# Step sizes from one stacked weight, memory tokens loaded before the scan ends, the first sample step between two thirds of Z

## The diff under test

The step sizes' weights lie as 48 columns (16 hi, 16 of zero, 16 lo), so two products per piece (the tokens' hi and lo parts) take the place of three; the output rows 0 to 15 and 32 to 47 are added on VectorE later. ScalarE copies them out of the banks before stage R ends, and the output projection O0 starts with two blocks beside one another, not one. The memory tokens have a tile of their own, and their load is issued when TensorE has formed the last step's exponents, not at the end of K. The first sample step's first half stands between the second and last third of the first Z unit, and ScalarE takes its exponents before it copies Z out. Tiles are moved in SBUF to make room (left out here).

```diff
-D_BCAST, D_TURN = 10, 13
+D_BCAST, D_TURN = 13, 16
...
-            d_wh = sb(c, "d_wh", [P, NT * NH], F32R)
-            d_wl = sb(c, "d_wl", [P, NT * NH], F32R)
+            d_ws = sb(c, "d_ws", [P, NT, 48], F32R)
...
-            m_raw = vm[:].rearrange("p a (k m) -> p (a k) m", m=NM)
...
+                    m_raw = sb(cm, "m_raw", [P, NT, NM])
...
+            sp.wait_ge(k_seg, STEPS)
+            sp.dma_start(m_raw[:], A["memT"]).then_inc(m_in, 16)
             sp.wait_ge(k_hd, 2 * NC)
             sp.dma_start(O["h_prompt"], k_h[:]).then_inc(stored, 16)
             enter_after(sp, "K")
-            sp.dma_start(m_raw, A["memT"]).then_inc(m_in, 16)
...
-            project(J_DT, d_wh, d_wl, NH, lambda c: None)
+            for c in range(3):
+                for k in range(NT):
+                    for x in (xh, xl):
+                        last = mm(bank[0:48, 3 * (J_DT % 2) + c, 0:CW], d_ws[:, k, :], x[:, k, CW * c:CW * c + CW],
+                                  start=k == 0 and x is xh, stop=k == NT - 1 and x is xl)
+                last.then_inc(proj_ready, 1)
             leave_phase(pe)
...
-            out_project(0, U_ORG, 1, after_recurrence, ssd_prelude)
+            out_project(0, U_ORG, 2, after_recurrence, ssd_prelude)
...
-            project_unit(J_Z, U_Z, lambda c: pe.wait_ge(proj_evac, 3 * (NT + 1) + 3 * (XBC - 2) + c + 1))
...
                 if e == 1:
-                    pe.wait_ge(z0_evac, 3)
                     enter_after(pe, "C")
...
                 if e:
                     pe.wait_ge(k_yd, e)
+                else:
+                    pe.wait_ge(z0_evac, 3)
...
-            for e in range(STEPS):
+            project_unit(J_Z, U_Z, lambda c: pe.wait_ge(proj_evac, 3 * (NT + 1) + 3 * (XBC - 2) + c + 1),
+                         lambda i: before_scan(0) if i == 2 * NT - 1 else None)
+            for e in range(1, STEPS):
                 before_scan(e)
-                if e:
-                    finish_step(e - 1)
+                finish_step(e - 1)
...
-            fn(d_wh[:], d_w[:], ACT.Copy).then_inc(d_hi, 1)
+            dw = d_w[:].rearrange("p (k h) -> p k h", h=NH)
+            own.did(fn(d_ws[:, :, NH:2 * NH], dw, ACT.Copy, scale=0.0))
+            fn(d_ws[:, :, 0:NH], dw, ACT.Copy).then_inc(d_hi, 1)
...
+            for c in range(3):
+                act.wait_ge(proj_ready, 3 * J_DT + c + 1)
+                fn(d_raw[0:NH, CW * c:CW * c + CW], bank[0:NH, 3 * (J_DT % 2) + c, 0:CW], ACT.Copy)
+                fn(d_raw[32:48, CW * c:CW * c + CW], bank[32:48, 3 * (J_DT % 2) + c, 0:CW], ACT.Copy).then_inc(proj_evac, 1)
             end_phase(act, "R")
...
-                    for c in range(3):
-                        act.wait_ge(proj_ready, 3 * J_DT + c + 1)
-                        fn(d_ts[0:NH, CW * c:CW * c + CW], bank[0:NH, 3 * (J_DT % 2) + c, 0:CW], ACT.Identity,
-                           bias=d_hp[:, 0:1]).then_inc(proj_evac, 1)
+                    own.did(fn(d_ts[0:NH, :], d_raw[0:NH, :], ACT.Identity, bias=d_hp[:, 0:1]))
+                    fn(d_lw[:], d_raw[32:48, :], ACT.Copy).then_inc(d_exp, 1)
...
                 if e == 0:
+                    act.wait_ge(stored, 48)
+                if e == 1:
                     act.wait_ge(proj_ready, 3 * J_Z + 3)
...
-                    dve.wait_ge(proj_evac, 3 * NT + 3)
+                    dve.wait_ge(d_exp, 1)
+                    own.did(tt_(d_ts[0:NH, :], d_ts[0:NH, :], d_lw[:], ALU.add))
+                    own.settle()
                     softplus_begin(d_ts[0:NH, :], d_da[:])
```

More of the change, by code:

```diff
@@ L56 @@
 PARTS = 4
+M_ROOM = 48
 U_RG = 0
@@ L168, in hybrid_step @@
         cg = top.enter_context(ExitStack())
+        with ExitStack() as c:
+            d_raw = sb(c, "d_raw", [P, T])
         s_acs = sb(cg, "s_acs", [P, T], F32R)
@@ L219, in hybrid_step @@
         with ExitStack() as cs:
-            bc = sb(cs, "bc", [P, 4, T])
-            k_n = sb(cs, "k_n", [P, NG, 2, 4 * Q], F32R)
             with ExitStack() as c:
                 c_t = sb(c, "c_t", [P, PADW + 1])
-                k_nr = sb(c, "k_nr", [P, NG, 2, 4 * Q])
-                c_edge = sb(c, "c_edge", [P, XBC, 27])
                 c_y = sb(c, "c_y", [P, 2, PADW + 1])
-                c_xpad = sb(c, "c_xpad", [P, PADW + 1])
             k_h = sb(cs, "k_h", [P, D])
-            k_L = sb(cs, "k_L", [P, 2, HG, Q])
             k_EA = sb(cs, "k_EA", [P, 2, 4, Q])
             k_sk = sb(cs, "k_sk", [P, 2, 4, Q])
-            k_xs = sb(cs, "k_xs", [P, 2, HG, HD])
-            k_xd = sb(cs, "k_xd", [P, 2, HG, HD])
             k_bt = sb(cs, "k_bt", [P, 2, Q])
@@ L236, in hybrid_step @@
             e_bt = sb(cs, "e_bt", [ST, NG, NS])
+            k_n = sb(cs, "k_n", [P, NG, 2, 4 * Q], F32R)
+            bc = sb(cs, "bc", [P, 4, T])
+            with ExitStack() as c:
+                c_edge = sb(c, "c_edge", [P, XBC, 27])
+                c_xpad = sb(c, "c_xpad", [P, PADW + 1])
+                k_nr = sb(c, "k_nr", [P, NG, 2, 4 * Q])
+            k_L = sb(cs, "k_L", [P, 2, HG, Q])
+            k_xs = sb(cs, "k_xs", [P, 2, HG, HD])
+            k_xd = sb(cs, "k_xd", [P, 2, HG, HD])
             e_bm = sb(cs, "e_bm", [3 * ST, 2, NS], F32R)
@@ L255, in hybrid_step @@
                 z_ss = sb(c, "z_ss", [P, NG, T])
+                with ExitStack() as cm:
+                    m_room = sb(cm, "m_room", [P, M_ROOM])
+                    m_raw = sb(cm, "m_raw", [P, NT, NM])
                 z_sq = sb(c, "z_sq", [P, T])
@@ L1244, in _ @@
                 fn(r_xpad[:, cols], r_t[:, cols], ACT.Sqrt, scale=-0.25).then_inc(rg_root, 1)
+            act.wait_ge(dw_in, 96)
+            act.wait_ge(const_set, 3)
+            for c in range(3):
+                act.wait_ge(proj_ready, 3 * J_DT + c + 1)
+                fn(d_raw[0:NH, CW * c:CW * c + CW], bank[0:NH, 3 * (J_DT % 2) + c, 0:CW], ACT.Copy)
+                fn(d_raw[32:48, CW * c:CW * c + CW], bank[32:48, 3 * (J_DT % 2) + c, 0:CW], ACT.Copy).then_inc(proj_evac, 1)
             end_phase(act, "R")
@@ L1250, in ssd_prelude @@
                     act.wait_ge(d_zero, 1)
-                    act.wait_ge(dw_in, 96)
-                    for c in range(3):
-                        act.wait_ge(proj_ready, 3 * J_DT + c + 1)
-                        fn(d_ts[0:NH, CW * c:CW * c + CW], bank[0:NH, 3 * (J_DT % 2) + c, 0:CW], ACT.Identity,
-                           bias=d_hp[:, 0:1]).then_inc(proj_evac, 1)
+                    own.did(fn(d_ts[0:NH, :], d_raw[0:NH, :], ACT.Identity, bias=d_hp[:, 0:1]))
+                    fn(d_lw[:], d_raw[32:48, :], ACT.Copy).then_inc(d_exp, 1)
                 if q == 0:
@@ L1322, in _ @@
                         fn(z_0[:, CW * c:min(CW * c + CW, SEQ)], src, ACT.Copy).then_inc(z0_evac, 1)
-                    act.wait_ge(stored, 48)
                 if e >= 2:
@@ L1375, in _ @@
                         fn(m_h[:, h:h + 4, :], m_raw[:, h:h + 4, :], ACT.Copy).then_inc(m_hid, 1)
+                if k == 1:
+                    act.wait_ge(m_lod, 2)
                 if k == NT - 1:
@@ L1586, in _ @@
             dve.wait_ge(d_hi, 1)
-            tt_(d_wl[:], d_w[:], d_wh[:].bitcast(F32), ALU.subtract).then_inc(d_lo, 1)
+            tt_(d_ws[:, :, 2 * NH:3 * NH], d_w[:].rearrange("p (k h) -> p k h", h=NH), d_ws[:, :, 0:NH].bitcast(F32),
+                ALU.subtract).then_inc(d_lo, 1)
             dve.wait_ge(rpar_in, 48)
@@ L1666, in ssd_prelude @@
                     tt_(s_acs[32:48, :], d_acum[:], s_acs[0:NH, :].bitcast(F32), ALU.subtract).then_inc(d_low, 1)
-                    dve.wait_ge(d_exp, 1)
+                    dve.wait_ge(d_exp, 2)
                     dve.wait_ge(ident_in, 16)
```

## The computation

```python
proj = xf @ w_in                                    # all input columns
rg_x, rg_gate, ssd_xbc, ssd_z, ssd_dt, xa_q, xa_gate = split(proj)
rg_u = causal_conv(rg_x);  rg_out = rg_lru(rg_u) * silu(rg_gate)
xbc = silu(causal_conv(ssd_xbc));  s_x, s_b, s_c = split(xbc)
dt = softplus(ssd_dt + ssd_dt_bias)                 # 16 heads: the step sizes
s_y, ssd_h = ssd_chunked(s_x, dt, -exp(ssd_a_log), s_b, s_c, h0)   # chunks of 128
ssd_out = rms_norm((s_y + ssd_d * s_x) * silu(ssd_z)) * norm_g
mk, mv = mem @ w_mem_k, mem @ w_mem_v               # 256 memory tokens
xa_out = softmax(q @ mk.T / 16) @ mv * silu(xa_gate)
mix = concat(rg_out, ssd_out, xa_out) @ w_out
y = layer_norm(ALPHA * x + mix)
```

## The kernel as it stood

| | |
|---|---|
| median of 3 runs | 1212.53 us |
| profiled execution, its span | 1211.07 us, 1209.1 us |
| TensorE busy (matmuls) | 1176.1 us, 97% |
| VectorE, ScalarE, GpSimd busy | 579.3, 439.1, 347.7 us |
| chain that ended last | TensorE 86%, VectorE 5%, ScalarE 4%, issue 2%, GpSimd 2%, DMA 1% |
| mean granted clock of TensorE | 0.991 of full speed |

### Profiler output for the unedited kernel

One profiled execution on the slowest core, in us unless ns is written; L12 is line 12 of the kernel. 1 busy time (PEld: TensorE's weight loads), 2 busy tenths in 40 slices (PEclk: granted clock), 3 DMA queues, 4 the chain that ended last, 5 costly groups with the idle time before them and its releaser, 6 DMA issues.

```text
span 1209.1 us, 17868 instructions
## 1 busy us (share of the span) xinstructions
PE 1176.1 (97%) x7561; PEld 1106.3 (91%) x7561; DVE 579.3 (48%) x755; ACT 439.1 (36%) x719; POOL 347.7 (29%) x221
## 2 busy tenths in 40 slices
PE   7999999999999999999989999999999999999996
PEld 7999999799999999777789999999998889999995
DVE  6766666662156776667441566111003442444256
ACT  6556655542033222544352543111223332232124
POOL 1111211122121221577565551312210002124432
PEclk9999999999999999899999999999999999999998
DMA  7111110154321101121323324634101331435112
GB/s 272 57 40 44 46 51 18 33 169 132 118 81 36 53 18 41 42 99 71 128 99 105 109 81 161 201 103 175 42 12 38 130 145 60 152 140 173 41 55 89
DMA packets 43726, 110.71 MB, mean 92 GB/s; under 512 B 5584, under 2 KB 26208, under 8 KB 41216
## 3 DMA queue, kind: packets, MB, share of 16 engines
q1 hardware_dynamic: 26560, 87.93, 20.6%
q10 hardware_dynamic: 17088, 21.64, 5.9%
HBM read 89.32 MB, written 20.24 MB: 91 GB/s over the span
## 4 chain that ended last, share of the span: by engine, by line
PE 86%; DVE 5%; ACT 4%; issue 2%; POOL 2%; DMA 1%; ACTq 0%; POOLq 0%; DVEq 0%
PE bank L667 25%; PE bank L669 25%; PE bank L668 24%; PE bank L827 2%; PE bank L1049 2%; PE bank L1060 2%; POOL mix L618 2%; ACT k_sk L1329 1%; ACT k_L L1338 1%; DVE k_EA L1762 1%; DVE k_EA L1760 1%; PE bank L1037 1%; PE bank L1072 1%; ACT o_res L1498 1%; PE bank L1093 1%
## 5 line engine op out<-in xcount | busy, mean ns | idle before, releaser
L571 POOL TENSOR_TENSOR wlo<-wraw,whi 128x1024 fp32r<-128x1024 f32 x84 | 211.9, 2527 | 716.8 <-ACT whi L1141 716.8
L667 PE MATMUL bank<-xh,whi 128*128 128x352 f32 x1248 | 407.2, 326 | 10.6 <-DVE wlo L1558 8.4
L669 PE MATMUL bank<-xh,wlo 128*128 128x352 f32 x1248 | 401.4, 322 | 0.0
L668 PE MATMUL bank<-xl,whi 128*128 128x352 f32 x1248 | 401.3, 322 | 0.0
L667 PEld LDWEIGHTS bank<-xh,whi 128*128 128x128 f32 x1248 | 235.1, 188 | 16.8 <-DVE wlo L1558 8.4
L668 PEld LDWEIGHTS bank<-xl,whi 128*128 128x128 f32 x1248 | 235.5, 189 | 0.9
L669 PEld LDWEIGHTS bank<-xh,wlo 128*128 128x128 f32 x1248 | 235.0, 188 | 0.0
L667 PE MATMUL bank<-o_mh,whi 128*128 128x352 f32 (+2 forms) x456 | 148.5, 326 | 1.4 <-ACT z_ss L1362 0.7
L669 PE MATMUL bank<-o_mh,wlo 128*128 128x352 f32 (+2 forms) x456 | 147.6, 324 | 0.0
L668 PE MATMUL bank<-ml,whi 128*128 128x352 f32 (+2 forms) x456 | 147.0, 322 | 0.0
L1141 ACT ACTIVATE whi<-wraw 128x1024 fp32r<-128x1024 f32 x87 | 91.9, 1059 | 137.5 <-DVE o_part L1574 105.0
(11 more groups left out here) (277 smaller groups left out, 1713.8 us busy)
## 6 DMA issues: line engine op xcount, KB each, us to landing
wraw<-in_w_stream SPq DMA_DIRECT2D x92, 512.0 KB, 3.3
partial<-o_part ACTq DMA_DIRECT2D x48, 176.0 KB, 1.8
b_kv<-in_cache_k SPq DMA_DIRECT2D x8, 1024.0 KB, 4.9
b_kv<-in_cache_v SPq DMA_DIRECT2D x8, 1024.0 KB, 5.1
mix<-in_xT SPq DMA_DIRECT2D x8, 528.0 KB, 7.6
o_part<-in_xT ACTq DMA_DIRECT2D x24, 176.0 KB, 2.6
o_part<-partial ACTq DMA_DIRECT2D x24, 176.0 KB, 2.9
wraw<-in_h0T SPq DMA_DIRECT2D x8, 512.0 KB, 3.2
```

Of the source, the lines that this page charges most:

```text
L571: nc.gpsimd.tensor_tensor(lo_of(n), wraw[:, n % RAW, :], hi_of(n).bitcast(F32), ALU.subtract).then_inc(lo_done, 1)
L667: mm(out, lh, rh, start=first, stop=False)
L668: mm(out, lh, rl, start=False, stop=False)
L669: return mm(out, ll, rh, start=False, stop=last)
```

## On the chip

Faster: a run takes 0.88% less time than it did.

The changed kernel takes 1201.68 us (median of 4 runs, 1199.6 to 1202.7) against 1212.32 us (4 runs of the kernel before beside them): ratio 0.9912, 95% interval 0.9895 to 0.9929. That is 10.6 us faster. The profiled execution, from which the rows of the changed kernel come, was the fastest of the four (1199.6 us); the median lies 2.1 us above it.

What follows compares the result with a forecast made beforehand. TensorE, busy 97% of the span, was taken to bound the kernel. The terms 3.9 + 3.6 + 0.4 = 7.9 us off 1212.53 gave about 1204.7 us, 8 in 10 between 1202.3 and 1207.2.

Steps and rivals of the forecast that it cites:

- three causes: Step-size projection 3.9 us, hole before the memory keys 3.6 us, wait between the first sample steps 0.4 us.
- The step sizes: Step-size projection at the end of stage R: 24 fewer products at 0.164 us take 3.9 us off TensorE.
- VectorE's end of the recurrence: End of stage R: stays at 236.65 us; TensorE reaches the output projection about 4 us before VectorE is free.
- ScalarE's copies out of the banks: At the step-size projection: the copies fall into ScalarE's free time.
- Two output blocks beside one another: Output projection's start: one block would wait for the last four split tiles; two give twice the work per tile.
- The tokens: Memory keys after the scan: loading tokens some 7 us earlier saves TensorE's 3.6 us stand, less perhaps a little.
- The wait between the sample steps: First sample steps: the last Z third covers TensorE's 0.42 us wait, counted as 0.4 us.
- the wait at the fourth step: Two steps after the wait between the first sample steps: TensorE's 0.92 us wait stays.
- The clock in the first scan steps: First scan steps: granted clock is lower for some microseconds; a shift could give or take 2 us.
- The feared losses: Scan held up, split tiles late, lower clock longer: three losses of about 4 us give 1217 us; slower 0.01.

## Review

### Why the prediction was right in its three causes and too small in the sum

The gain of 10.6 us by medians (11.6 us between the two profiled executions) has no single cause. The largest part is the stretch of 4.58 us from one Z unit after the scan to the next (a Z unit is TensorE's products for one block of the gate z), which the earlier load of the memory tokens shortened. Beside it the traces show 3.84 us from the step sizes' projection, 2.00 us from a shorter stretch at half clock early in the scan, and 0.64 us from the first sample step's place; 0.54 us is spread over the rest.

Two sizes in my sum failed. I put the tokens' load at 3.6 us, the time that TensorE stands before the memory keys, where the stretch shortened by 4.58 us, since a chain over the other engines sets it. And I put the lower clock in the first scan steps at nothing, where the trace has 2.00 us. With both the sum is 3.9 + 4.6 + 0.4 + 2.0 = 10.9 us, against 10.6 measured; how much of the clock's part belongs to the change stays open.

**The step sizes: right.** I counted 24 products at 0.164 us, 3.9 us, and said that VectorE's end of the recurrence wouldn't bound them. The output projection starts 3.84 us earlier relative to the first product. With 24 products of zeros put back it started 3.77 us later again, and the kernel took 1206.12 us, not 1201.68 (its trace also lost 1.7 us at the end, to the clock). ScalarE's copies out of the banks fell into its free time, as I said: VectorE ends the recurrence at 236.56 us, before at 236.65, and begins the split tiles at 239.73, before at 239.82. A product with 48 output rows came 0.16 us behind the last, as one with 16 did, for 352 columns, though its weight load took 0.122 us and not 0.095. The Trainium skill ("TensorE: Matmul & The Clock Gate", section "Back-to-back issue gap") gives the gap of a single product by the streamed columns alone, N / 2.4 + 2.5 ns; an estimate by that page is 149 ns for 352 columns, a little under the measured 160. The section adds that in a row of weight loads and products both set the spacing; here the longer load didn't change it.

**Two output blocks beside one another: right, without a price of its own.** I wrote that one block alone would soon stand waiting for the split tiles (the lo parts that VectorE makes of the recurrence's output), and that two would cover that. With two there was no such wait. With one block put back TensorE waited 2.51 us at the fifth tile, and its products then ran at half the clock (1.2 GHz) for 3.4 us; the next stage came 4.35 us later, and the kernel took 1204.69 us, not 1201.68. In this kernel the shorter projection is a gain only together with work that TensorE can do in the time.

**The tokens: the place right, the term mis-sized.** I counted TensorE's hole (the time it stands) before the first memory keys, 3.6 us, less a little for the split weights of the next Z block. The stretch from Z unit to Z unit shortened by 4.58 us. TensorE wasn't what set it. From ScalarE's split of the tokens a chain runs over VectorE (the tokens' lo part, the first Z gate), ScalarE (the next weights' hi part) and GpSimd (their lo part) to the next Z unit, and it took 14.70 to 14.77 us in the traces of both kernels and of all six experiments, whether the hole before the keys was 3.58 us, 2.40, filled with products or not there. The stretch is the time to the split plus that chain: 8.30 + 14.73 = 23.03 before, 3.68 + 14.77 = 18.45 after. With the tokens loaded late again and 22 more products on TensorE, which left no hole, the stretch was only 0.26 us longer than with the hole left empty. So the term was the shift of the chain's start, 4.62 us. I had given it myself ("about 4 to 5 us before it starts now") and then counted the smaller number. The chain of the kernel before showed it too: through these 20 us it never touches TensorE. A second sign was there: after the change TensorE still waits 1.02 us at that Z unit, for the same GpSimd operation as in the 0.29 us wait before.

Two limits to that number. With the load put back to its late place, but into its new tile, the split began only 3.42 us later, since the load took 5.34 us and not 6.54; so 3.4 of the 4.62 us are shown to come from the earlier issue, and what made the load shorter stays open. And as whole kernels the term is smaller: the earlier load alone, without the two other parts, made the kernel 2.9 us faster (1.8 to 4.2), though its stretch shortened by 3.89 us, since 1.5 us went at the end, where the norm's last products ran at half clock.

Before, the keys' products ran at half clock behind the hole (TensorE's mean clock from Z unit to Z unit was 0.93); that cost nothing to speak of, since GpSimd came as late (14.70 us behind the split) with the keys at the full clock, when the changed kernel was run with the tokens loaded late.

**The wait between the sample steps: right.** I counted 0.4 us for the first sample step's place between two thirds of the first Z unit. With the step put back behind Z, the third step started 0.44 us later after that unit's start; between the traces of before and after it is 0.64 us. But the wait at the fourth step, which I said would stay, grew from 0.92 to 1.53 us: before, TensorE was at half clock ahead of it and came to it later (the fourth step started 6.37 us after the third, not 5.42).

**The clock in the first scan steps: named, not counted, and only partly explained.** I allowed 2 us either way and put none of it in the sum; the trace shows 2.00 us on the good side. Before, TensorE's clock is at half from 488.5 to 498.8 us, after from 488.7 to 492.1. But this stretch scatters: with the first sample step between the thirds of Z, third to fifth step of the scan took 13.11, 13.13, 13.13, 14.50 and 14.65 us; with it behind Z, 15.11, 15.12 and 14.49. The means are 1.2 us apart and the groups overlap, and the timed run with the step behind Z (1203.36 us) isn't apart from the changed kernel (1201.68) by their intervals. That the step's place shortens the stretch is possible; it isn't shown. The clock differs between executions of one kernel too: those of the kernel before have spans from 1208.0 us at a mean clock of 0.993 to 1210.7 at 0.990, those of the changed kernel from 1197.5 at 0.996 to 1200.6 at 0.994. The profiled execution of the changed kernel is the fastest of its four, so part of its 2.00 us may well be luck.

**The feared losses: none.** I had named three: the scan held up by the earlier load, split tiles late for both blocks, a longer time at half clock. The early load and its traffic left the scan alone: from the fifth step to the first Z unit behind the scan it is 93.57 us before and 93.58 after. TensorE didn't wait for the split tiles, and the time at half clock was shorter, 3.4 us and not 10.2. With the chain's 4.6 in place of 3.6 the sum would have been 8.9 us and the forecast 1203.6; the rest of the way to 1201.68, 1.9 us, is about as much as the clock gave in the trace.

### What to carry to other kernels

Where the chain that ended last leaves the main engine for many microseconds, as for 20 us here, look at what an earlier start does to the chain's start (4.62 us), not at the main engine's hole (3.6 us); 3.6 us of work put into such a hole moved the stretch by 0.26 us. Shortening a main engine's work next to a fixed end of another engine pays only if other work stands ready for the time: without the second block the 3.84 us were lost again. Up to 1 us more may lie in the store of the prompt state, which now releases the split 2.92 us after its start: in the two runs where it took 0.7 us longer to land, the stretch was 0.7 us longer. Shortening it wasn't tried.

### What the runs showed of the hardware

A VectorE operation on 32 columns took 2.3 us while GpSimd worked, longer than one of 1024 columns ahead of it (1.22 us), and it lies in the chain from the tokens' split to the next Z unit. VectorE in the kernel before:

```profile
607.18 1.22 DVE L1844 SCALAR_TENSOR_TENSOR z_t<-z_t,w_room 128x1024 f32<-128x1024 f32 x1
608.32 2.33 DVE L1846 SCALAR_TENSOR_TENSOR z_t<-z_t,z_0s 128x32 f32<-128x32 f32 x1
```

GpSimd beside it:

```profile
607.81 2.79 POOL L571 TENSOR_TENSOR wlo<-wraw,whi 128x1024 fp32r<-128x1024 f32 x1 [10.82 <-ACT whi L1141]
```

It ends at 610.65 us, as GpSimd's subtraction does (610.60); in the changed kernel it took 2.40 us beside one of 2.85. The Trainium skill ("SBUF — State Buffer", section "SBUF: two separate sides") describes a port pair that the two engines share: where a VectorE operation has two inputs in SBUF and GpSimd's reads SBUF, the one that starts first holds the pair for its whole length and the other is blocked; both traces agree.

The granted clock fell to half behind TensorE's hole of 3.58 us and behind one of 2.51 us, and stayed full behind one of 2.40. The length of the hole alone doesn't tell: behind the same hole of 1.55 us ahead of the norm's last 16 products it fell in two traces (5.41 us for the products) and stayed full for them in the six others (3.72 us). With identical code in the scan, the time at half clock there was 3.4 us in one trace (0.13 x 2 x 13.11) and 7.0 in another (0.24 x 2 x 14.50).
